# RWKV chunk inverse: powers and key products as 64-row block-diagonal products, the growing inverse kept in 32-row blocks with a PSUM bank of its own

## The diff under test

W, its transpose and the keys become block-diagonal over two neighbouring chunks: 64 rows by 64 columns with zeros off the diagonal. `mask` writes each plane twice, with masks `pairmask` that keep one chunk's rows each. `power` and `keys` then multiply on `half` (two slices of 64 partitions) instead of `quad`. The growing inverse stays in 32 columns (`GROWN`), is multiplied by the block-diagonal power on `half`, and its product goes to bank 6 or 3 (`GROW_BANK`) for every s; DVE always waits for PE's `t_more`. `solve` keeps its 16 products. ACT copies 512 columns for s = 1 to 3 and 256 for s = 4. Products per head and turn: s = 1: 16 of 64 columns; s = 2 and 3: 16 of 64 and 8 of 32; s = 4: 8 of 64 and 8 of 32; s = 5: 8 of 32; keys: 8 of 96. `sel` goes, `KK` moves to another buffer.

```diff
-        PW = [self.work(at + 896 * hh, (7, P)) for hh in range(2)]
+        PAIR = 4 * 64
+        by_pair = lambda x: x.rearrange("p z (b c) -> p z b c", b=4)
+        FIRST = [by_pair(self.work(n, (3, PAIR))) for n in (at, 20224)]
+        NEXT = [by_pair(x) for x in (self.work(at + 768, (2, PAIR)), self.h_free[:, 6, :].rearrange("p (z c) -> p z c", z=2))]
+        GROWN = [self.work(at + 1280 + P * hh, (4, CHUNK)) for hh in range(2)]
+        planes_at = lambda hh, z, x: FIRST[hh][:, z:z + x] if z < 3 else NEXT[hh][:, z - 4:z - 4 + x]
+        plane = lambda hh, z: planes_at(hh, z, 1)[:, 0]
+        GROW_BANK = (6, 3)
...
             def power(n, s, hh):
...
-                if s == 4 and hh == 0:
+                if s == 2 and hh == 0:
                     pe.wait_ge(sg["qk_in"], sg.at("qk_in", n + 1))
...
+                squares = self.ps[:, 4 + hh, :].rearrange("p (x b c) -> p x b c", x=2, b=4)
                 if s < 5:
+                    for b in range(4):
+                        for o in half:
+                            last = nc.tensor.matmul(squares[o, 0, b, :], other[o, b, :], one[o, b, :], start=True, stop=True)
+                        if s < 4:
+                            for o in half:
+                                last = nc.tensor.matmul(squares[o, 1, b, :], one[o, b, :], other[o, b, :], start=True, stop=True)
                     last.then_inc(sg["sq"], 1)
-                if s > 3:
+                if s > 1:
                     for b in range(4):
...
+                        for o in half:
+                            last = nc.tensor.matmul(self.ps[o, GROW_BANK[hh], CHUNK * b:CHUNK * b + CHUNK], one[o, b, :], GROWN[hh][o, b, :],
+                                                    start=True, stop=True)
                     last.then_inc(sg["t_more"], 1)
...
             def keys(n, hh):
...
+                    for o in half:
+                        last = nc.tensor.matmul(self.ps[o, 4 + hh, b * 96:(b + 1) * 96], plane(hh, 0)[o, b, :],
+                                                Z[o, hh, b, :], start=True, stop=True)
...
             def mask(n, hh):
...
+                for j in range(2):
+                    m = pairmask[:, j, 3 * (n % 2):3 * (n % 2) + 3, :].unsqueeze(2).to_broadcast([P, 3, 4, CHUNK])
+                    tt(FIRST[hh][:, :, :, CHUNK * j:CHUNK * j + CHUNK], planes[:, 0:3], m, ALU.mult)
+                m = cmask[:, 4 * (n % 2) + 2:4 * (n % 2) + 4, :].unsqueeze(2).to_broadcast([P, 2, 4, CHUNK])
+                tt(GROWN[hh], planes[:, 2], m[:, 0], ALU.mult)
+                tt(ZB[:, hh, :, 64:96], planes[:, 3], m[:, 1], ALU.mult).then_inc(sg["masked"], 1)
...
             def power(n, s, hh):
...
+                v.wait_ge(sg["t_more"], sg.at("t_more", 8 * n + 2 * (s - 2) + hh + 1))
+                more = small(self.ps[:, GROW_BANK[hh], 0:P])
+                tt(GROWN[hh], GROWN[hh], more, ALU.add).then_inc(sg["t_in"], 1)
```

More of the change, by code:

```diff
@@ L74, in shape_constants @@
     c["cmask"] = np.concatenate([p > q, p < q, p > q, p <= q, p < q, p > q, p < q, p >= q, p == q], 1).astype(np.float32)
[L75 to L79, removed]
+    halves = np.zeros((P, 2, 6, CHUNK), np.float32)
+    for j in range(2):
+        own = np.arange(P)[:, None] // CHUNK % 2 == j
+        for x, m in enumerate((p > q, p < q, p > q, p < q, p > q, p < q)):
+            halves[:, j, x] = m & own
+    c["pairmask"] = halves.reshape(P, -1)
     id64 = np.zeros((P, 64), np.float32)
@@ L102, in shape_constants @@
     return c
-RESIDENT = ("ident", "ones", "blk64", "rot", "cmask", "m_le", "m_ge", "sel", "id64", "small")
+RESIDENT = ("ident", "ones", "blk64", "rot", "cmask", "m_le", "m_ge", "pairmask", "id64", "small")
 class Signals:
@@ L3599, in rwkv_turn0 @@
         tile = lambda n: self.work(n, (SEQ,))
-        return dict(w_lora=self.work(20992, (3, SEQ)), KK=tile(20224), SG=tile(17152), CUM=tile(17664), AA=tile(18176), EX=tile(18688),
+        return dict(w_lora=self.work(20992, (3, SEQ)), KK=self.rs[:], SG=tile(17152), CUM=tile(17664), AA=tile(18176), EX=tile(18688),
                     BHX=tile(13824), BB=tile(14336), KD=tile(14848), BS=tile(0), KA=self.tmp[:, 0, :], KSQ=self.tmp[:, 1, :],
@@ L3638, in rwkv @@
         cmask = self.c["cmask"][:].rearrange("p (x t) -> p x t", t=CHUNK)
+        pairmask = self.c["pairmask"][:].rearrange("p (j x t) -> p j x t", j=2, t=CHUNK)
         half = [slice(64 * hh, 64 * hh + 64) for hh in range(2)]
@@ L3791, in power @@
             def power(n, s, hh):
-                w, z = PW[hh], 1 + 3 * ((s + 1) % 2)
+                z = 1 + 3 * ((s + 1) % 2)
+                one, other = plane(hh, z), plane(hh, z + 1) if s < 5 else None
                 if s == 1:
@@ L3797, in power @@
                     pe.wait_ge(sg["t_in"], sg.at("t_in", 10 * n + 2 * (s - 2) + hh + 1))
-                if s == 4 and hh == 0:
+                if s == 2 and hh == 0:
                     pe.wait_ge(sg["qk_in"], sg.at("qk_in", n + 1))
[L3800 to L3811, removed]
-                if s < 5:
+                squares = self.ps[:, 4 + hh, :].rearrange("p (x b c) -> p x b c", x=2, b=4)
+                if s < 5:
+                    for b in range(4):
[4 more added lines that the diff above has]
+                                last = nc.tensor.matmul(squares[o, 1, b, :], one[o, b, :], other[o, b, :], start=True, stop=True)
                     last.then_inc(sg["sq"], 1)
-                if s > 3:
+                if s > 1:
                     for b in range(4):
[L3816 to L3819, removed]
+                        for o in half:
+                            last = nc.tensor.matmul(self.ps[o, GROW_BANK[hh], CHUNK * b:CHUNK * b + CHUNK], one[o, b, :], GROWN[hh][o, b, :],
+                                                    start=True, stop=True)
                     last.then_inc(sg["t_more"], 1)
@@ L3825, in solve @@
                 for b in range(4):
[L3826 to L3829, removed]
+                    for o in quad:
+                        last = nc.tensor.matmul(self.ps[o, 4 + hh, b * 96:(b + 1) * 96], GROWN[hh][o, b, :],
+                                                ZB[o, hh, b, :], start=True, stop=True)
                 last.then_inc(sg["z_full"], 1)
@@ L4089, in power @@
                 z, x = 1 + 3 * (s % 2), 1 if s == 4 else 2
-                copy(PW[hh][:, z:z + x, :], self.ps[:, 4 + hh, 0:x * P].rearrange("p (x c) -> p x c", x=x))\
+                copy(planes_at(hh, z, x), self.ps[:, 4 + hh, 0:x * PAIR].rearrange("p (x b c) -> p x b c", x=x, b=4))\
                     .then_inc(sg["sq_in"], 1)
@@ L4252, in mask @@
                 planes = self.ps[:, 4 + hh, :].rearrange("p (x b t) -> p x b t", x=4, b=4)
[L4253 to L4256, removed]
+                for j in range(2):
+                    m = pairmask[:, j, 3 * (n % 2):3 * (n % 2) + 3, :].unsqueeze(2).to_broadcast([P, 3, 4, CHUNK])
[3 more added lines that the diff above has]
+                tt(ZB[:, hh, :, 64:96], planes[:, 3], m[:, 1], ALU.mult).then_inc(sg["masked"], 1)
             def first_power(hh):
-                tt(small(PW[hh][:, 6, :]), small(PW[hh][:, 2, :]),
-                   cmask[:, 8, :].unsqueeze(1).to_broadcast([P, 4, CHUNK]), ALU.add).then_inc(sg["t_in"], 1)
+                tt(GROWN[hh], GROWN[hh], cmask[:, 8, :].unsqueeze(1).to_broadcast([P, 4, CHUNK]), ALU.add).then_inc(sg["t_in"], 1)
             def mask_qk(n, hh):
```

## What the kernel has to compute

```
sa    = S @ a_t
S     = S * w_t + sa (x) b_t + v_t (x) k_t
y_t   = S @ r_t
```

## The kernel as it stood

| | us |
|---|---|
| median of 3 runs | 3317.59 |
| lowest, highest | 3312.4, 3318.45 |
| the profiled execution: its own time | 3322.03 |
| its span, first to last instruction | 3320.0 |
| of that, the RWKV stage (first scores to the end of the last turn) | 2038 to about 2350 |
| mean granted TensorE clock | 0.985 |

### Its profile

How to read it: one execution, slowest core, us unless ns; L and a number is a source line. 1 busy time by engine, 2 the same in 40 slices (tenths; PEclk the granted TensorE clock), 3 DMA queues, 4 the chain that set the end, 5 groups by cost and what they waited for, 6 DMA issues and landing times.

```text
span 3320.0 us, 61870 instructions
## 1 busy us (share of the span) xinstructions
PE 3168.6 (95%) x24916; PEld 2434.4 (73%) x24916; DVE 1907.2 (57%) x2433; ACT 1252.3 (38%) x2222; POOL 1286.1 (39%) x734
## 2 busy tenths in 40 slices
PE   6999899999999989999999998888999999999999
PEld 3466688887767767788887876666688888488887
DVE  6377465564464555655555685555467555753444
ACT  4455421224555555531223533333322224242223
POOL 0145244445646544344444332000255444044444
PEclk9999999999999999999999999899999999999999
DMA  8142254443434333245443221000155443023332
GB/s 316 52 127 84 71 190 147 175 171 107 108 81 125 114 87 96 76 162 173 162 166 107 77 72 43 10 14 20 44 200 187 133 162 105 15 89 95 100 96 89
DMA packets 284683, 369.20 MB, mean 111 GB/s; under 512 B 63368, under 2 KB 212396, under 8 KB 274220
## 3 DMA queue, kind: packets, MB, share of 16 engines
q1 hardware_dynamic: 280106, 355.22, 33.6%
q10 hardware_dynamic: 4354, 10.83, 0.8%
HBM read 353.39 MB, written 12.58 MB: 110 GB/s over the span
## 4 chain that ended last, share of the span: by engine, by line
PE 65%; issue 13%; DVE 8%; POOL 6%; DVEq 3%; ACT 2%; DMA 1%; SPq 0%; ACTq 0%; POOLq 0%
PE ps L578 10%; PE ps L579 10%; PE ps L582 10%; POOL w_lo L566 5%; PE ps L2153 2%; PE ps L2154 2%; PE ps L2155 2%; PE ps L1403 2%; PE ps L1309 1%; PE ps L2183 1%; PE ps L2184 1%; PE ps L2185 1%; DMA bias<-big 1%; PE ps L2193 1%; PE ps L1415 1%
## 5 line engine op out<-in xcount | busy, mean ns | idle before, releaser
L566 POOL TENSOR_TENSOR w_lo<-w_raw,w_hi 128x1024 fp32r<-128x1024 f32 x288 | 716.2, 2487 | 986.0 <-ACT w_hi L557 986.0
L578 PE MATMUL ps<-h_hi,w_hi 128*128 128x512 f32 x2304 | 900.1, 391 | 10.7 <-DVE h_lo L988 3.7
L579 PE MATMUL ps<-h_hi,w_lo 128*128 128x512 f32 x2304 | 898.2, 390 | 0.0
L582 PE MATMUL ps<-h_lo,w_hi 128*128 128x512 f32 x2304 | 822.1, 390 | 0.0
L557 ACT ACTIVATE w_hi<-w_raw 128x1024 fp32r<-128x1024 f32 x288 | 305.5, 1061 | 1065.0 <-PE ps L582 1056.4
L578 PEld LDWEIGHTS ps<-h_hi,w_hi 128*128 128x128 f32 x2304 | 433.5, 188 | 106.3 <-POOL w_lo L566 7.7
L582 PEld LDWEIGHTS ps<-h_lo,w_hi 128*128 128x128 f32 x2304 | 433.5, 188 | 90.4
L579 PEld LDWEIGHTS ps<-h_hi,w_lo 128*128 128x128 f32 x2304 | 433.6, 188 | 89.5
L2077 POOL TENSOR_TENSOR w_lo<-w_raw,w_hi 128x512 fp32r<-128x512 f32 x208 | 270.8, 1313 | 322.0 <-ACT w_hi L2346 318.1
L988 DVE TENSOR_TENSOR h_lo<-big,h_hi 128x512 fp32r<-128x512 f32 x100 | 243.1, 2431 | 228.0 <-ACT h_hi L557 227.9
L741 DVE SCALAR_TENSOR_TENSOR big<-yT,cond,big 128x2048 f32<-128x2048 f32 x63 | 177.6, 2819 | 84.8 <-DMA yT<-in_ada_w 84.5
(11 more groups left out here) (561 smaller groups left out, 5233.1 us busy)
## 6 DMA issues: line engine op xcount, KB each, us to landing
w_raw<-in_mlp_w SPq DMA_DIRECT2D x128, 512.0 KB, 3.6
yT<-in_ada_w SPq DMA_DIRECT2D x56, 1024.0 KB, 5.8
w_raw<-in_dil_w_in SPq DMA_DIRECT2D x192, 256.0 KB, 3.0
w_raw<-in_ffn_w_up SPq DMA_DIRECT2D x176, 256.0 KB, 3.0
w_raw<-in_ffn_w_down SPq DMA_DIRECT2D x44, 512.0 KB, 3.5
h_free<-in_ada_w SPq DMA_DIRECT2D x18, 1024.0 KB, 5.0
w_raw<-in_ab_w_in SPq DMA_DIRECT2D x70, 256.0 KB, 2.9
yT<-in_ada_w SPq DMA_DIRECT2D x32, 512.0 KB, 6.1
```

The lines of the kernel that those rows point to most:

```text
L566: self.nc.gpsimd.tensor_tensor(self.w_lo[:, s, :], self.w_raw[:, s, :], self.w_hi[:, s, :].bitcast(F32), ALU.subtract).then_inc(sg["w_spli ...
L578: self.nc.tensor.matmul(out, w_hi, h_hi, start=start, stop=False)
L579: self.nc.tensor.matmul(out, w_lo, h_hi, start=False, stop=False)
L582: return self.nc.tensor.matmul(out, self.w_hi[:, s, lo:lo + P], self.h_lo[:, h, :], start=False, stop=stop)
```

## A guess before measuring

PE's in-order list was taken to set the pace, with instructions scarce. Terms 32 - 5 + 8 - 5 - 13 + 3 = +20 us on 3322.0 gave 3342.0, or 3337.6 on the median's scale; range 3300 to 3365.

## On the chip

Change in run time: +0.47%.

The changed kernel takes 3332.83 us (median of 5 runs, 3330.58 to 3337.94) against 3317.59 (3306.34 to 3321.13) for the kernel before beside it: 15.2 us more, ratio 1.0047 with a 95% interval of 1.0033 to 1.0061. The forecast was 3337.6, slower. The profiled execution took 3330.82 us, span 3328.8; its RWKV stage, from the first scores to the first output product behind the last turn, lasts 322.7 us against 308.3. The stage is 14.4 us longer, while the two profiled executions are 8.8 us apart (spans 3328.8 and 3320.0): outside the stage the one after is 5.6 us shorter, so this pair tells where the time lies better than how much it is.

The account below looks back on a forecast made before the run.

Parts of the forecast that it names:

- PE's pairs: In `power`, 44 pairs of 64-row weights replace the products on quarters and take more PE time: +32 us.
- The last rival: Weight loads and columns don't overlap in a stream of 64x64 products: 70 us more, 3408; chance 0.06.
- Shape changes: PE's chain steps get shorter because products after them now have their own shape: -5 us (0 to -10).
- Instructions: Fewer instructions end the 9.7 us of stalls in `power` and some 3 us in `news`: -13 us (0 to -31.3).
- Keys: In `keys`, four pairs of 96 columns stream as long as the 16 products now: 0.
- Masks: DVE's added mask products delay the state update that PE's second chain step awaits: +8 us (0 to 9.5).
- Clock: With a sixth of the time at 1.2 GHz, longer steps and mask wait cost more: +3 us (-9 to +6).
- Waits that hide something: Longer PE steps fill gaps in PE's 9.2 us of waits for the state update: -5 us (0 to -9).
- At nothing: ACT's longer copies, DVE's adds, the new `qk_in` wait and the dropped `sel` load were priced at about 0.
- instructions are the real limit: Rival: all 31.3 us of PE's supply stalls in `news`, `scores` and `power` go; -20, so 3297; chance 0.23.
- The prediction's sign of being wrong: The prediction is wrong if a turn gets shorter than 39 us, or if pairs run closer than 0.1 us.

Follow-up runs that it names:

- e1: Changed kernel with `power` back on the four partition quarters, 176 products per head and turn in place of 88: 3351.2 us, ratio 1.0099 to the kernel before.
- e11: Changed kernel with DVE's second chain step moved ahead and the key products back on quarters: 3320.19 us, ratio 1.0004 to the kernel before.
- e2: Kernel before with only the change's extra mask work added, into a buffer nobody reads: 3332.78 us, ratio 1.0048.
- e9: Kernel before with the extra mask work, unread, and DVE's second chain step moved ahead of the second head's masks: 3320.09 us, ratio 1.0001.
- e3: Changed kernel with one DVE line moved: the second chain step goes between the two heads' masks; 3314.19 us, ratio 0.9986 to the kernel before.
- e6: Changed kernel with DVE's second chain step moved ahead and useless PE products where PE waits: 3314.49 us, ratio 0.9982 to the kernel before.
- e10: Changed kernel with DVE's second chain step moved ahead and its tenth moved ahead of the unit keys: 3314.3 us, ratio 0.9982 to the kernel before.
- e5: Kernel before with DVE's second chain step moved behind the first head's mask: 3318.74 us, ratio 0.9992.
- e8: Kernel before with DVE's second chain step moved ahead and useless PE products where PE waits: 3319.75 us, ratio 1.0004.
- e12: Kernel before with DVE's second chain step moved ahead and its tenth moved ahead of the unit keys: 3319.57 us, ratio 0.9996.
- e4: Changed kernel with useless PE products, whose results nothing reads, put where PE waits: 3317.41 us, ratio 0.9999 to the kernel before.

## Afterwards

### Why the prediction was right, and which steps were not

The direction and the total were right (+15 against +20), but the total in part by luck: the terms other than the masks add up to +12 and the masks have +8, where the runs give -2 to -5 for the one and 16 to 19 for the other. Two errors of opposite sign cancel, and it got slower by the masks, not by the pairs. The steps, in the order of the prediction:

- **PE's pairs, +32**: measured +34.3 in `power`, in a stage with more time at the low level. The pair of 64 columns costs 0.117 us (0.124 forecast from `state_out`'s 32-column pairs, range from 0.115), so 32 columns more cost nothing there; that the 64 by 64 weights set the pace is argued from this, not tested. The last rival, weight loads that don't overlap, is out.
- **Shape changes, -5**: measured -6.7 over the chain steps, and 0.26 to 0.16 us where `power` follows. The Trainium skill's rule (TensorEngine Tiling (Array Packing), Key Properties), that a change of tiling mode drains TensorE and a change of tile does not, agrees with that 0.10 us.
- **Instructions, -13**: "issue" fell by 16.9 us, gone from `power` as forecast and still 17.3 us in `scores` and `news` (18 forecast), with 60 packets (61 forecast). The term was near, and the price of supply was still too low: e1 adds 17 us with twice the products, partly through the clock.
- **Keys, 0**: wrong. PE's time for them was right (-2.2 us), but the 8 products that each head and turn no longer issues are worth about 6 us at `news` (e11); I had some 3 us of this under instructions.
- **Masks, +8** (0 to 9.5): this is the step that failed. DVE's added time was right (1.30 us a turn, 1.36 forecast), and so was its place, ahead of the second chain step. But I priced the wait alone, and took the whole of DVE's time as wait. e2 gives 16 us, of which the wait is at most 6.4; e9 gives 0 for the same work one place later. Most of the price lies in the granted clock, which falls with the wait: e2's executions have 43 us more at the low level.
- **Clock, +3** (-9 to +6): as a net term about right, since the kernel's clock over all executions is 0.9830 after and 0.9830 to 0.9843 before, but by two effects that cancel. I sized it by the pairs at the low level, and named the longer wait for the masks without a price. The runs tie the clock to PE's waits: with the second chain step's wait gone the change raises it (0.9865 to 0.9874 in e3, e6 and e10, against 0.9832 to 0.9837 in e5, e8 and e12); with that wait left in, as in the kernel after, the rise is gone. e4 gives 15 us back by filling them, e3 18.6 by removing them; in the stage both have about 35 us less at the low level than the kernel after.
- **Waits that hide something, -5**: all waits but issue stayed at 13.2 to 13.5 us, at second chain steps 3.6 us more (5.4 in place of 1.8), and about as much less elsewhere. Near.
- **At nothing**: `power` waits 0.8 us for ACT's longer copies in the whole stage, and no wait of PE names `mask_qk`. Right, as long as PE isn't early: e10 brought ACT's copies out, at 4.0 us.

So by the parts the change is a trade worth 2 to 5 us (`power` and `keys` together: 34 us of PE time against supply, shape changes and clock) and mask work that costs 16 to 19 us only because of where it stands. The rival "instructions are the real limit" had the sign of the trade right, and would have had the sign of the whole but for that place. e3, e6 and e10, at 0.9982 to 0.9986, are 2 to 6 us below the kernel before; that is less than the 0.2% (6.6 us) that the prediction took for no change, though their intervals lie below 1. The prediction's sign of being wrong, a turn under 39 us, came up only in turns 0 and 7, which had been under it before; turn 0 did get shorter, 31.7 to 27.5 us.

Left open: what else decides how long the clock stays down. Behind the same wait of 1.34 us for the tenth chain step in turn 3 it is 0.50 over the next 10.2 us in the kernel after (2174.6 to 2184.8) and 0.83 over 10.2 us in e3 (2170.0 to 2180.2), and turn 1 ran at 0.68 in e2 and e12 but at 0.92 in the kernel after. And how much of e1's 17 us is supply and how much the clock behind its stalls.

### What to carry to other kernels

Price added work on an engine that doesn't set the pace by what stands behind it on that engine, and then ask what the bounding engine's wait does to its clock: here the clock cost more than the wait. The cure was one moved line: let the dependency chain's step go first and the bulk work after it. And when small products are packed into fewer and larger ones, look for the gain not in their own lines but where the stalls of instruction supply fall, here in the dense products that follow.

### What was not expected of the hardware

- PE's time on useless work can pay: e4 has 24 MATMUL records more in the stage (7,800 against 7,776) and is 15 us faster, at a clock of 0.94 in place of 0.89.
- At the low level a pair of 64 columns takes 0.21 us against 0.12, nearly twice, and the whole stretch of 9.4 us behind 1.17 + 0.57 us of standing still ran at 0.50, though PE was busy through all of it.
- Instructions come in packets of 16.4 KB (1.26 MB / 77 before), and PE waits for them 36.2 us in the stage before, up to 3.0 us at a time. The Trainium skill (Runtime: NRT & Kernel Launch, Instruction fetch mechanics) has the block size, and says that the fetch is mostly hidden behind issue; where small fp32 products stand close together the trace doesn't agree.
